# Two bias tables instead of one, built one head pair ahead, in a hybrid attention layer on eight cores

### What does this kernel compute?

```python
def na_latent(q, k, v, ck, cv, rel_bias):
    ...
    bias = rel_bias[:, dr[:, None, :, None], dc[None, :, None, :]].astype(jnp.float32)
    nb_logits = jnp.einsum('brqhd,brikhd->bhrqik', qg, k_blk).astype(jnp.float32) * scale + bias[None]
    nb_logits = jnp.where(col_mask[None, None, None, :, None, :], nb_logits, NEG_INF)
    ...
    ctx_logits = jnp.einsum('brqhd,blhd->bhrql', qg, ck).astype(jnp.float32) * scale
    p = softmax_f32(jnp.concatenate([nb_logits, ctx_logits], axis=-1))
    ...
```

### Which lines change?

U and Gb0 each get a second buffer. The build becomes a function, `build_bias`; pair 0 is built where it was, and pair c+1 between the projections and the attention of pair c. In `normalize_pair`, for both mixers, the copy into ostd goes from ACT to DVE, and ostd and osts have two buffers instead of three.

```diff
--- before.py
+++ after.py
@@ -569,14 +569,14 @@
             cvB = sb("cvB", [128, 2, 2, 256], BF16, mx)
             cst = sb("cst", [128, 2, 512], F32, mx)
             PnT = [sb(f"PnT{i}", [128, 512], BF16, mx) for i in range(4)]
-            ostd = [sb(f"ostd{i}", [128, 512], F32, mx) for i in range(3)]
-            osts = [sb(f"osts{i}", [128, 512], F32, mx) for i in range(3)]
+            ostd = [sb(f"ostd{i}", [128, 512], F32, mx) for i in range(2)]
+            osts = [sb(f"osts{i}", [128, 512], F32, mx) for i in range(2)]
             kvst = [sb(f"kvst{i}", [128, 128], F32, mx) for i in range(2)]
             nas = new_scope()
             kT = sb("kT", [128, T], BF16, nas)
             vA = sb("vA", [128, 20, 256], BF16, nas)
-            Gb0 = sb("Gb0", [64, 2, 14, 2, 64], BF16, nas)
-            U = sb("U", [128, 2, 23, 64], BF16, nas)
+            Gb0s = [sb(f"Gb0_{i}", [64, 2, 14, 2, 64], BF16, nas) for i in range(2)]
+            Us = [sb(f"U{i}", [128, 2, 23, 64], BF16, nas) for i in range(2)]
             negm = sb("negm", [128, 64], F32, nas)
 
             S.dma("sp", negm[:], c_negm, writes=["negm"])
@@ -640,13 +640,13 @@
             OB = [4, 5]
 
             def normalize_pair(units, dst_full):
-                k = nextbank("ost", [0, 1, 2])
+                k = nextbank("ost", [0, 1])
                 ncols = units[0].ncols
                 for u in units:
                     hh, bo = u.hh, u.bo
                     dp = slice(64, 128) if hh == 0 else slice(0, 64)
                     sp_ = slice(0, 64) if hh == 0 else slice(64, 128)
-                    S.op("act", L("copy", ostd[k][sp_, 0:ncols], banks[bo][dp, 0:ncols]), reads=[PK(bo)],
+                    S.op("dve", L("tensor_copy", ostd[k][sp_, 0:ncols], banks[bo][dp, 0:ncols]), reads=[PK(bo)],
                          writes=[("ostd", k)])
                     if u.sink_h is None:
                         S.op("dve", L("tensor_copy", osts[k][sp_, 0:ncols], banks[bo][sp_, 0:ncols]),
@@ -775,6 +775,36 @@
 
             NA_PLANS = [na_plan(t) for t in range(4)]
 
+            def build_bias(c):
+                U = Us[c % 2]
+                Gb0 = Gb0s[c % 2]
+                ukey = ("U", c % 2)
+                gkey = ("Gb0", c % 2)
+                for hh in range(2):
+                    h = 2 * c + hh
+                    for s2 in range(2):
+                        S.dma(wq, Gb0[0:64, hh, :, s2, :],
+                              bass.AP(scrP_h, (h * 15 + s2) * 127, [[1, 64], [127, 14], [1, 64]]),
+                              reads=["scrP"], writes=[gkey])
+                for hh in range(2):
+                    for piece in range(2):
+                        b = nextbank("tr", [6, 7])
+                        for a7 in range(7):
+                            a_ = 13 - (piece * 7 + a7)
+                            S.op("pe", L("matmul", banks[b][:, a7 * 64:(a7 + 1) * 64],
+                                         Gb0[0:64, hh, a_, :, :].rearrange("p s k -> p (s k)"), jrev_b[0:64, 0:64],
+                                         start=True, stop=True, skip_group_check=True),
+                                 reads=[gkey, "jrev_b"], writes=[PK(b)])
+                        S.op("dve", L("tensor_tensor", U[:, hh, 9 + piece * 7:16 + piece * 7, :],
+                                      banks[b][:, 0:448].rearrange("p (a q) -> p a q", q=64),
+                                      negm[:].unsqueeze(1).to_broadcast([128, 7, 64]), ALU.add),
+                             reads=[PK(b), "negm"], writes=[ukey])
+                    S.op("dve", L("tensor_copy", U[:, hh, 1:8, :], U[:, hh, 13:20, :]), reads=[ukey], writes=[ukey])
+                    S.op("dve", L("tensor_copy", U[:, hh, 0, :], U[:, hh, 12, :]), reads=[ukey], writes=[ukey])
+                    S.op("dve", L("tensor_copy", U[:, hh, 8, :], U[:, hh, 20, :]), reads=[ukey], writes=[ukey])
+                    S.op("dve", L("memset", U[64:128, hh, 0, :], NEG), reads=[ukey], writes=[ukey])
+                    S.op("dve", L("memset", U[0:64, hh, 8, :], NEG), reads=[ukey], writes=[ukey])
+
             for c in range(4):
                 slot = c % 2
                 wv = wslot[slot][:, 0:3072].rearrange("p (k n) -> p k n", k=8)
@@ -783,30 +813,8 @@
                     S.dma(wq, wv[:, :, i * 128:(i + 1) * 128],
                           Wd["w_in"][:, base + c * 128:base + (c + 1) * 128].rearrange("(k p) n -> p k n", p=128),
                           writes=[skey])
-                for hh in range(2):
-                    h = 2 * c + hh
-                    for s2 in range(2):
-                        S.dma(wq, Gb0[0:64, hh, :, s2, :],
-                              bass.AP(scrP_h, (h * 15 + s2) * 127, [[1, 64], [127, 14], [1, 64]]),
-                              reads=["scrP"], writes=["Gb0"])
-                for hh in range(2):
-                    for piece in range(2):
-                        b = nextbank("tr", [6, 7])
-                        for a7 in range(7):
-                            a_ = 13 - (piece * 7 + a7)
-                            S.op("pe", L("matmul", banks[b][:, a7 * 64:(a7 + 1) * 64],
-                                         Gb0[0:64, hh, a_, :, :].rearrange("p s k -> p (s k)"), jrev_b[0:64, 0:64],
-                                         start=True, stop=True, skip_group_check=True),
-                                 reads=["Gb0", "jrev_b"], writes=[PK(b)])
-                        S.op("dve", L("tensor_tensor", U[:, hh, 9 + piece * 7:16 + piece * 7, :],
-                                      banks[b][:, 0:448].rearrange("p (a q) -> p a q", q=64),
-                                      negm[:].unsqueeze(1).to_broadcast([128, 7, 64]), ALU.add),
-                             reads=[PK(b), "negm"], writes=["U"])
-                    S.op("dve", L("tensor_copy", U[:, hh, 1:8, :], U[:, hh, 13:20, :]), reads=["U"], writes=["U"])
-                    S.op("dve", L("tensor_copy", U[:, hh, 0, :], U[:, hh, 12, :]), reads=["U"], writes=["U"])
-                    S.op("dve", L("tensor_copy", U[:, hh, 8, :], U[:, hh, 20, :]), reads=["U"], writes=["U"])
-                    S.op("dve", L("memset", U[64:128, hh, 0, :], NEG), reads=["U"], writes=["U"])
-                    S.op("dve", L("memset", U[0:64, hh, 8, :], NEG), reads=["U"], writes=["U"])
+                if c == 0:
+                    build_bias(0)
                 chk(6)
                 chk(100 + 10 * c + 0)
                 for t in range(NT):
@@ -840,6 +848,10 @@
                               reads=[("kvst", ks)], final=True)
                 chk(7)
                 chk(100 + 10 * c + 1)
+                if c + 1 < 4:
+                    build_bias(c + 1)
+                U = Us[c % 2]
+                ukey = ("U", c % 2)
                 stages = []
                 for t in range(4):
                     units = tuple(Unit(hh, 512, yT[:, c, t * TILE:(t + 1) * TILE], None)
@@ -851,19 +863,19 @@
                         N = nr * 64
                         q0 = (r0 - 8 * t) * 64
 
-                        def emitS(bs, j=j, r0=r0, N=N, runs=runs):
+                        def emitS(bs, j=j, r0=r0, N=N, runs=runs, U=U, ukey=ukey):
                             if len(runs) == 1:
                                 off, idx0, n = runs[0]
                                 mm(banks[bs][:, 0:2 * N], ident_b[:],
                                    U[:, :, idx0:idx0 + n, :].rearrange("p h a q -> p h (a q)"),
-                                   True, False, ["U", "ident_b"], PK(bs))
+                                   True, False, [ukey, "ident_b"], PK(bs))
                             else:
                                 first = True
                                 for (off, idx0, n) in runs:
                                     for hh in range(2):
                                         mm(banks[bs][:, hh * N + off * 64:hh * N + (off + n) * 64], ident_b[:],
                                            U[:, hh, idx0:idx0 + n, :].rearrange("p a q -> p (a q)"),
-                                           first, False, ["U", "ident_b"], PK(bs))
+                                           first, False, [ukey, "ident_b"], PK(bs))
                                         first = False
                             mm(banks[bs][:, 0:2 * N], kT[:, j * 128:(j + 1) * 128], qT2[:, :, r0 * 64:r0 * 64 + N],
                                False, True, ["kT", "qT"], PK(bs))
```

### Where does the old version spend its time?

The page is one execution under the profiler, slowest core; times in us unless marked ns, Lnnn a source line. Parts: engine busy times, 40 slices in busy tenths (PEclk is TensorE's granted clock), DMA queues, the critical chain, the costliest instruction groups (busy, mean ns, idle before and its releaser), DMA issues.

```text
span 2655.4 us, 42480 instructions; the slowest of 8 cores (2638.2 to 2655.4 us)
## 1 busy us (share of the span) xinstructions
PE 2114.2 (80%) x11501; PEld 1038.5 (39%) x11501; DVE 1492.9 (56%) x2003; ACT 691.1 (26%) x1271; POOL 137.1 (5%) x169
## 2 busy tenths in 40 slices
PE   2459999999995377668476874998779999999985
PEld 2224444444441154445153542443224444444434
DVE  1456566666566543443556563333465766667668
ACT  1440011110016253455144242221241111111123
POOL 0000000000000100000100000110000000000000
PEclk9669999999997598889798986999889999999997
DMA  7732222334322512100311003232844321231103
GB/s 162 128 48 41 41 40 41 45 52 64 55 79 82 56 24 28 8 9 9 57 19 13 3 1 56 29 33 29 183 166 159 40 33 25 31 42 25 25 1 159
DMA packets 177226, 142.07 MB, mean 54 GB/s; under 512 B 73962, under 2 KB 144994, under 8 KB 176738
## 3 DMA queue, kind: packets, MB, share of 16 engines
q0 software_dynamic: 141776, 70.17, 21.3%
q1 hardware_dynamic: 35218, 69.19, 7.6%
HBM read 175.36 MB, written 34.14 MB: 79 GB/s over the span
## 4 chain that ended last, share of the span: by engine, by line
PE 73%; DVE 10%; DMA 9%; issue 4%; ACT 3%; DVEq 0%; SPq 0%; ACTq 0%; POOL 0%; POOLq 0%
PE bank L199 73%; DVE osts L199 3%; DVE xT L199 3%; DMA wslot<-w_in 2%; DMA xnt<-scrX 2%; DVE rstd L199 2%; DMA stg<-x_tok 1%; ACT hT L199 1%; DVE tmpn L199 1%; ACT PnT L199 1%; DMA yT<-w_out 1%; DMA Gb<-scrP 1%; DVE xnt L199 1%; DMA nk_na<-kvst 1%; DMA prow<-norm_ffn 0%
## 5 line engine op out<-in xcount | busy, mean ns | idle before, releaser
L199 PE MATMUL bank<-hT,wslot 128*128 128x512 bf16 x4912 | 1152.1, 391 | 126.3 <-DVE wslot L199 70.0
L199 PEld LDWEIGHTS bank<-hT,wslot 128*128 128x128 bf16 x4912 | 489.1, 100 | 741.2 <-issue 200.5
L199 DVE SCALAR_TENSOR_TENSOR xT<-bank,scal,xT 128x512 f32<-128x512 f32 x880 | 658.7, 749 | 118.8 <-PE bank L199 69.5
L199 PE MATMUL bank<-actb,wslot 128*128 128x512 bf16 x1760 | 417.4, 379 | 4.1 <-DVE xT L199 4.0
L199 ACT ACTIVATE sgb<-bank 128x512 f32<-128x512 f32 x220 | 131.5, 598 | 1058.4 <-PE bank L199 1053.8
L199 DVE TENSOR_TENSOR actb<-bank,sgb 128x512 bf16<-128x512 f32 x220 | 152.2, 692 | 296.3 <-PE bank L199 289.7
L199 PEld LDWEIGHTS bank<-actb,wslot 128*128 128x128 bf16 x1760 | 171.1, 98 | 215.2 <-issue 11.3
L199 ACT ACTIVATE PnT<-bank 128x512 bf16<-128x512 f32 (+1 forms) x456 | 213.0, 547 | 74.6 <-PE bank L199 69.6
L199 PE MATMUL bank<-sqb,ones_b 128*128 128x512 bf16 x160 | 78.0, 566 | 102.4 <-ACT sqb L199 93.7
L199 DVE TENSOR_TENSOR sg<-bank,sg 128x512 f32<-128x512 f32 x80 | 55.3, 692 | 149.4 <-PE bank L199 149.4
L199 DVE RECIPROCAL osts<-osts 128x512 f32<-128x512 f32 x40 | 134.1, 3353 | 4.1
(11 more groups left out here) (101 smaller groups left out, 1408.6 us busy)
## 6 DMA issues: line engine op xcount, KB each, us to landing
adas<-w_ada POOLq DMA_DIRECT2D x16, 1024.0 KB, 11.0
stg<-x_tok SPq DMA_DIRECT2D x20, 512.0 KB, 5.0
scrX<-xT SPq DMA_DIRECT2D x5, 2048.0 KB, 7.2
xnt<-scrX SPq DMA_DIRECT2D x5, 2048.0 KB
scrX<-xnt SPq DMA_DIRECT2D x5, 2048.0 KB, 8.0
xT<-scrX SPq DMA_DIRECT2D x5, 2048.0 KB, 23.3
y_tok<-stg SPq DMA_DIRECT2D x20, 512.0 KB, 4.2
wslot<-w_in POOLq DMA_DIRECT2D x36, 256.0 KB, 4.4
```

The source lines that it names most:

```text
L199: return lambda e: getattr(e, method)(*a, **k)
```

### How long did it take before?

| | before |
|---|---|
| time, median of 2 (range) | 2662.13 us (2661.71 to 2662.54) |
| profiled execution: time, span of its slowest core | 2656.98 us, 2655.4 us |
| PE busy | 2114.2 us (80%) |
| DVE busy | 1492.9 us (56%) |
| ACT busy | 691.1 us (26%) |
| chain that ended last | PE 73%, DVE 10%, DMA 9%, issue 4%, ACT 3% |

### What happened to the run time?

New time over old: 0.9929, so faster.

The change takes 2639.91 us (median of 11), the kernel before 2661.03 us (median of 10): a ratio of 0.9929, 95% interval 0.9917 to 0.9940, about 19 us faster. In some executions of either kernel the cores of one die ran some per cent longer at a lower clock, and the ratios and lengths given here leave those executions and cores out, while the medians of times do not. The forecast was 2654 us, range 2632 to 2673. The profiled execution took 2637.48 us.

A forecast was written before the change was run, and what follows sets the result against it. Around the change PE was taken to work only as fast as DVE lets it. A neighbourhood gain of 27 us less a windowed loss of 21 gave net 6, plus perhaps 2 from the clock: 2654 us, range 2632 to 2673.

The forecast's parts named there:

- a gain of 27 us in the neighbourhood stage: Neighbourhood stage: with the build ahead of the attention, projections end near 62 instead of 73.5; less 2.5 us build, 9 us, three times.
- a loss of 21 in the windowed stage: Windowed stage: normalisations at 7.6 us let DVE set the pace and end about 5 us later, four times, stage end included.
- a clock that falls less often: Whole kernel: perhaps 2 us gained from the clock, beyond the net 6 us of the two stages.
- the prediction's step on what the moved build is worth: After neighbourhood attentions: PE does three groups of eight projection matmuls, then needs kT's cast; the fourth starts some 47 us after attention's start.
- PE end some 3 us sooner: Neighbourhood attention: freeing ACT ends PE some 3 us sooner, while five normalisations of 7.5 us keep DVE until about where it ended.
- The prediction's strongest way to slower: Both attentions: DVE's backlog reaches the output banks, PE stalls, the moved build gains only 3 us each: 2680; slower had 0.04.
- the 17.35 us between attention and projections: Neighbourhood stage before: from attention's end at 988.5 to projections at 1005.85, on the path three times, including 13.79 us bias-matmul wait.
- the forecast that the cast follows the normalisations at once: After neighbourhood attentions: kT's cast stands behind the normalisations on DVE, and PE needs it after three groups of eight matmuls.
- A normalisation was put at 7.6 us on DVE: Windowed attention: a DVE copy of 0.69 us, gap up to 0.17, lengthens each normalisation by about 1.7 us from 5.96.

### Why was the prediction right, and where it was off?

The measured outcome is 2639.91 us against 2661.03, a ratio of 0.9929. The prediction said within 2% and 2654 us, some 8 us faster; direction and range hold. It set a gain of 27 us in the neighbourhood stage, from building the bias table ahead of the attention, against a loss of 21 in the windowed stage, from normalisations that take DVE longer, since their copies into ostd, out of PSUM, move to it from ACT. Both terms have the right sign and the right mechanism: the neighbourhood stretch shortened by 33 us, from 393.8 to 360.7, and the windowed one grew by 15, from 331.5 to 346.7. Each size was off by 6 us, and both to the same side. The prediction added 2 us for a clock that falls less often; no run shows that term by itself, and what the runs show is the two sizes.

**The main cause.** After each neighbourhood attention the next projections wait for DVE's last normalisation, and the change takes nearly everything else out from between the two. The table gives three lengths for the three pairs of heads that another pair follows (medians over the cores, read from the timelines of PE and DVE; the third row from cores 0 to 3). The last column ends with the first projection where the build still stands between, and with the fourth group of eight matmuls where the build was moved, since three groups then run ahead.

| kernel | attention on PE, us | its start to DVE's last multiply, us | from there to the projections, us |
|---|---|---|---|
| before | 38.7, 39.3, 40.4 | 48.6, 49.1, 50.3 | 7.5, 7.9, 7.5 |
| the change | 35.3, 35.9, 35.5 | 48.0, 48.5, 48.2 | 0.9, 1.3, 0.9 |
| build moved, copies on ACT | 39.8, 40.6, 39.7 | 49.6, 50.5, 49.6 | 3.6, 3.9, 3.6 |
| copies on DVE, build not moved | 34.1, 34.1, 37.0 | 46.8, 46.7, 49.7 | 3.8, 3.8, 4.2 |
| before, one wait reordered | 38.7, 39.4, 43.8 | 48.5, 49.2, 53.6 | 3.7, 3.7, 3.7 |

Each part of the change gives half of the 33 us. With the build moved and the copies left on ACT the neighbourhood stretch is 376.8 us (17 gained); with the copies moved and the build left in place it is 376.4 (17 gained). The build's half is the filling of U gone from that path and three groups of projections done while DVE still normalises. Of the copies' half some 11 us are a chain of waits that fell away, told below, and some 6 are the freeing of ACT. The loss belongs to the copies alone: with them on DVE in the neighbourhood stage only, the windowed stretch is 335.3 us and the whole kernel at a ratio of 0.9898. That is lower than the change's 0.9929, though the two intervals overlap.

**The projections run on for three groups and then wait for kT's cast.** This was the prediction's step on what the moved build is worth, and it came out as forecast: PE does 24 matmuls at once after the first attention and then waits 8.26 us for the cast (DVE's copy of the projected k out of its bank), which follows the last normalisation on DVE. The term was under-sized because all three pairs were taken from the first. From an attention's first score matmul to the end of the next q and k projections it was 75.3, 76.6 and 78.0 us before and is 62.9, 62.0 and 63.2 with the change (medians): 12.5, 14.6 and 14.7 us gained, where 11.5 was forecast for each. Against that the three builds ahead of the attentions cost about 11 us in all instead of 7.5.

**Freeing ACT shortened the attention, which was worth little.** The prediction had PE end some 3 us sooner and DVE about where it did, and counted on no gain from the first. PE's attention shortened by 3.4 to 4.9 us, its waits for the exponentials (PnT) by 18.7 us in the stage (from 20.2 to 1.5), and DVE ended 0.6, 0.6 and 2.1 us earlier. What stands next waits for DVE, so only DVE's part counts. The last pair, put at nothing, gained 1.6 us though its attention shortened by 4.6: there the weights of the windowed stage are loaded only after DVE's last multiply. The prediction's strongest way to slower, PE stalled on full output banks inside the attentions, did not come: all eight attentions are shorter than before.

**The 3.68 us before the add into U were a chain of waits.** The prediction took DVE's way from the last multiply to the add as part of the 17.35 us between attention and projections and did not say what filled it. The scheduler waits for every matmul that read U unless DVE has already waited for a later one. With the copies on ACT, DVE reads the output banks after ACT and waits for ACT, so it knows of no late matmul, and the first add of the second to fourth pair carries 63 waits for PE, of which 62 are for older matmuls. Naming the bank first leaves one, and that alone makes the kernel before 8.5 us faster. With the copies on DVE, its first copy waits for PE itself, and the chain disappears. With only the build moved, kT's cast carries 49 waits instead and sits 2.71 us. So the forecast that the cast follows the normalisations at once came out by luck: it holds only because the copies moved to DVE in the same change, for a reason that the prediction did not have.

**The windowed loss was over-sized.** A normalisation was put at 7.6 us on DVE and is 7.28, so that the four steps between the five reciprocals of an attention take 29.2 us instead of 26.0: 3.1 us more, where DVE was forecast to end about 5 us later. DVE is the limit there: from the start of the second attention to its last multiply it takes 44.5 us instead of 41.7, and PE waits 19.28 us instead of 11.67 for it, though PE itself ends the attention earlier (26.7 us instead of 31.6). Each of the four pairs is 3.1 to 3.6 us longer (medians), 13.6 of the 15 us measured; the prediction had 21.

The same copy takes 581 ns on ACT in the kernel before and 686 ns on DVE in the change. The Trainium skill, page "Perfetto Trace Analysis", section "Optimizing Scalar/DVE Operations", gives ScalarE the smaller fixed cost of access to PSUM (about 51 ns against 125 for DVE), and says that work may be offloaded to ScalarE when DVE is saturated. The trace agrees in the direction of both: the copy is 105 ns shorter on ACT, and in the windowed stage, where DVE has no pause left, the stretch is 333.4 us with the copies on ACT and 346.7 with them on DVE.

What stays open: why the windowed stretch stayed nearly 4 us longer than before (335.3 against 331.5) with the copies back on ACT there, and whether the moved build with the wait reordered and the copies left on ACT in both stages would do as well as moving them. No run parts these.

### What carries over to other kernels?

When a change moves work from one engine to another, ask in each stage what is waited for at its end: here 40 copies moved from ACT to DVE gained 17 us in one stage and 40 like them lost 14 in the next, and the total hid both. PE's summed wait for the engine that gives work away is only the most that can be gained: 18.7 us of such waits went, and some 6 us came of it, because DVE was waited for behind the attention. The other 11 us came from waits that the scheduler no longer placed, so compare the waits too when an edit moves an instruction. Building a table ahead is worth only the distance to the next thing that waits for the same engine, here the cast of kT.

### What did the runs show of the hardware that was not expected?

A semaphore wait that is already satisfied is not free. Dropping 62 of them ahead of one DVE instruction, with nothing else changed, shortened PE's wait by 3.66 us (13.79 less 10.13), about 59 ns each. The 48 ahead of kT's cast with only the build moved are likewise followed by 2.71 us of idle time, about 56 ns each, though no run dropped those. The trace shows them only as idle time ended by "issue", with no releaser, so such a row in front of an instruction with many possible readers is worth a look at how many waits it carries.

The clock granted to PE averaged 0.54 over the 17.4 us between attention and projections before, in which PE was busy 1.62 us; 0.81 over the 8.9 us around the shorter wait of the change; and 0.53 over the 19.28 us of waiting after the second windowed attention. Values near 0.5 are the lower of the clock's two levels (1.2 of 2.4 GHz), and 0.81 is a mixture of both. Behind the shorter wait the clock was 0.87 over most of the remaining q and k projections:

```profile
988.50:1005.90 17.40, 1.62 (x30) 1.26 (x30) 12.12 (x15) 1.15 (x2) 0.79 (x1) 0.54 0.00 0
```

```profile
985.50:994.40 8.90, 0.64 (x4) 0.15 (x3) 8.17 (x9) 1.18 (x2) 0.00 (x0) 0.81 0.00 0
994.40:1008.00 13.60, 13.60 (x56) 5.74 (x56) 2.08 (x3) 3.55 (x6) 0.00 (x0) 0.87 0.00 0
1413.06:1432.34 19.28, 0.00 (x2) 0.03 (x2) 17.81 (x18) 0.00 (x0) 0.00 (x0) 0.53 0.00 0
```

(The first fence is the kernel before, the second the change, both windows of core 1 with the columns as above.)
